# Rotary halves exchanged by ScalarE, and the last MLP granule with tokens in rows

## The diff under test

Rotary: PE's multiplication of each rotary tile by a permutation matrix (halves_swapped, five times) is gone. ACT, which copied the tile from PSUM in one instruction, now copies it in four of 32 partitions, each to the other half's partitions, and DVE multiplies that copy by the sine table; a rotary pair then takes three PSUM tiles instead of four.

End: the last granule's down projection has g as the stationary operand and the weights as the moving one, so that it comes out with tokens on partitions, one bank for each block of 128 tokens and half of the features. PE turns the residual x to token rows before (residual), ACT copies it to SBUF. Each token block is then added, multiplied by the gain, squared and summed by ACT, normed and stored by itself. PE waits for both down chunks ahead of the first product. The turning of y and the sum of squares by matmul are gone.

```diff
-    out += [columns("kv_w_a_2", 0), (SLOT, 1, k_rope, P), ("tiles", 1)]
-    out += [x for p in range(4) for x in (q_heads(p), ("tiles", 1))] + [kv_heads(c) for c in range(2)]
+    out += [columns("kv_w_a_2", 0), (SLOT, 1, k_rope, P)]
+    out += [q_heads(p) for p in range(4)] + [kv_heads(c) for c in range(2)]
...
-        y_final, out_stage = at(4096, KT, S), at(8192, TT, D)
-        OUT_PIECES = [(half, t) for half in range(2) for t in range(TT)]
+        last_gain, last_squares, out_stage, x_rows = at(4096, KT, P), at(5120, 2, S), at(8192, TT, D), at(12288, TT, D)
+        row_sums, row_means, row_stds = rstd_col[:, 4:12], small[:, 32:36], rstd_col[:, 0:4]
...
+        free_banks = [s_bank[0], s_bank[1], pt_bank, o_bank]
+
+        def out_bank(tiles, t, half):
+            last_four = [tile_bank[(tiles + q) % 4] for q in range(4)]
+            return (last_four + free_banks)[2 * t + half]
...
+            out_rows = out.rearrange("(t p) n -> p t n", p=P)
+            for t in range(TT - 1):
+                sp.wait_ge(out_vector, 2 * t + 2)
+                sp.dma_start(out_rows[:, t, :], out_stage[:, t, :]).then_inc(stored, 16)
+            for half in range(2):
+                sp.wait_ge(out_vector, 2 * TT - 1 + half)
                 cut = slice(512 * half, 512 * half + 512)
-                sp.dma_start(out.rearrange("(t p) n -> p t n", p=P)[:, t:t + 2, cut], out_stage[:, t:t + 2, cut])\
-                  .then_inc(stored, 16)
-            sp.wait_ge(stored, 16 * 4)
+                sp.dma_start(out_rows[:, TT - 1, cut], out_stage[:, TT - 1, cut]).then_inc(stored, 16)
+            sp.wait_ge(stored, 16 * (TT + 1))
...
+                    if j == 1 and first_part == KT:
+                        between()
...
+            def residual(first):
+
+                if first == 0:
+                    pe.wait_ge(std_done, stats.n)
+                    pe.wait_ge(tile_taken, tile.n - 3)
+                else:
+                    pe.wait_ge(x_rows_taken, 4)
+                for q in range(4):
+                    for n in range(4):
+                        last = nc.tensor.transpose(free_banks[q][:, P * n:P * n + P],
+                                                   x[:, 4 * (q % 2) + n, P * (first + q // 2):P * (first + q // 2) + P], ident[:])
+                    last.then_inc(x_turned, 1)
+
+            def last_granule():
+
+                def products(t, half, ks):
+                    dst, slot = out_bank(tile.n, t, half)[:], (chunk.n + half) % 2
+                    for k in ks:
+                        if t == 0 and half == 0:
+                            pe.wait_ge(g_ready, g_n.n + k + 1)
+                        a_hi, a_lo = [g[:, k, P * t:P * t + P] for g in (g_hi, g_lo)]
+                        b_hi, b_lo = [quarter_view(v, slot)[:, k, :] for v in (w_hi, w_lo)]
+                        nc.tensor.matmul(dst, a_hi, b_hi, start=(k == 0), stop=False)
+                        nc.tensor.matmul(dst, a_hi, b_lo, start=False, stop=False)
+                        last = nc.tensor.matmul(dst, a_lo, b_hi, start=False, stop=(k == 3))
+                    if ks[-1] == 3:
+                        last.then_inc(out_full, 1)
+
+                pe.wait_ge(w_split, by_vector(chunk.n + 2))
+                pe.wait_ge(w_split_pool, by_pool(chunk.n + 2))
+                for ks in ((0, 1), (2, 3)):
+                    for t in range(2):
+                        for half in range(2):
+                            if ks[0] == 0:
+                                pe.wait_ge(tile_taken, tile.n - 3 + 2 * t + half)
+                            products(t, half, ks)
+                for t in range(2, TT):
+                    for half in range(2):
+                        pe.wait_ge(x_rows_taken, 2 * t + half + 1)
+                        products(t, half, range(4))
+
+            def mlp(last=False):
                 by_feature(arrive=h_n.n, between=lambda: stat(sq[:, 0, :]))
                 h_n.n += KT
                 by_feature()
                 down()
                 for n in range(7):
                     by_feature()
-                    by_feature()
-                    down()
+                    by_feature(between=lambda: residual(0), first_part=KT) if last and n == 6 else by_feature()
+                    if last and n == 6:
+                        residual(2)
+                        last_granule()
...
-            def halves_swapped(n):
-
-                b = next_bank()
-                pe.wait_ge(rope_copied, n + 1)
-                full(nc.tensor.matmul(b[:], swap[:], rope_raw[:, n % 2, :], start=True, stop=True))
-
-            halves_swapped(0)
...
             def rotated(n, tables, others=lambda: None):
 
                 settle()
-                dve.wait_ge(rope_copied, n + 1)
+                dve.wait_ge(rope_copied, 4 * n + 4)
                 take(lambda b: V.tensor_tensor(rope_a, b[:], tables[0], ALU.mult))
+                V.tensor_tensor(rope_b, rope_raw[:, n % 2, :], tables[1], ALU.mult).then_inc(rope_used, 1)
                 others()
-                take(lambda b: V.tensor_tensor(rope_b, b[:], tables[1], ALU.mult))
+                dve.wait_ge(rope_used, n + 1)
...
+            dve.wait_ge(gain_loaded, 16)
+            for t in range(TT):
+                for half in range(2):
+                    dve.wait_ge(out_full, 2 * t + half + 1)
+                    cut = slice(512 * half, 512 * half + 512)
+                    dve.wait_ge(x_rows_taken, 2 * t + half + 1)
+                    V.tensor_tensor(out_stage[:, t, cut], out_bank(tile.n, t, half)[:], x_rows[:, t, cut],
+                                    ALU.add).then_inc(last_added, 1)
+                    dve.wait_ge(last_added, 2 * t + half + 1)
+                    V.tensor_tensor(x_rows[:, t, cut], out_stage[:, t, cut],
+                                    last_gain[:, 4 * half:4 * half + 4, :].rearrange("p a b -> p (a b)"),
+                                    ALU.mult).then_inc(last_scaled, 1)
+                    if half == 0:
+                        dve.wait_ge(row_squared, 2 * t + 1)
+                        V.tensor_scalar(row_means[:, t:t + 1], row_sums[:, 2 * t:2 * t + 1], 1.0 / D, EPS,
+                                        ALU.mult, ALU.add).then_inc(mean_ready, 1)
+                dve.wait_ge(row_std, t + 1)
+                keep_order(V.reciprocal(row_stds[:, t:t + 1], row_stds[:, t:t + 1]))
+                settle()
+                for half in range(2):
+                    dve.wait_ge(last_scaled, 2 * t + half + 1)
+                    cut = slice(512 * half, 512 * half + 512)
+                    V.tensor_scalar(out_stage[:, t, cut], x_rows[:, t, cut], row_stds[:, t:t + 1], None, ALU.mult).then_inc(out_vector, 1)
...
+                def rows_of_x(first):
+                    for q in range(4):
+                        act.wait_ge(x_turned, 2 * first + q + 1)
+                        cut = slice(512 * (q % 2), 512 * (q % 2) + 512)
+                        A(x_rows[:, first + q // 2, cut], free_banks[q][:], ACT.Copy).then_inc(x_rows_taken, 1)
+
+                def up(granule, last=False):
                     for j in range(2):
+                        if last and j == 1:
+                            rows_of_x(0)
...
+                if following:
+                    down(True, following)
+                else:
+                    rows_of_x(2)
...
-                A(rope_raw[:, n % 2, :], tile_bank[tile.n % 4][:], ACT.Copy).then_inc(rope_copied, 1)
+                if n >= 2:
+                    act.wait_ge(rope_used, n - 1)
+                for q in range(4):
+                    A(rope_raw[32 * q:32 * q + 32, n % 2, :], tile_bank[tile.n % 4][32 * (q ^ 1):32 * (q ^ 1) + 32, :],
+                      ACT.Copy).then_inc(rope_copied, 1)
...
+            for t in range(TT):
+                for half in range(2):
+                    q = 2 * t + half
+                    act.wait_ge(last_added, q + 1)
+                    if q >= 2:
+                        act.wait_ge(row_squared, q - 1)
+                    A(last_squares[:, half, :], out_stage[:, t, 512 * half:512 * half + 512], ACT.Square,
+                      accum_out=row_sums[:, q:q + 1]).then_inc(row_squared, 1)
+                act.wait_ge(row_squared, 2 * t + 2)
+                act.wait_ge(mean_ready, t + 1)
+                A(row_stds[:, t:t + 1], row_sums[:, 2 * t + 1:2 * t + 2], ACT.Sqrt, scale=1.0 / D,
+                  bias=row_means[:, t:t + 1]).then_inc(row_std, 1)
```

More of the change, by code:

```diff
@@ L167, in build @@
         ones = sb("ones", [P, P])
-        swap = sb("swap", [P, P])
         rstd = sb("rstd", [P, 2, S])
@@ L286, in build @@
         gm_ready = sem("gm_ready")
-        y_ready = sem("y_ready")
-        last_sq = sem("last_sq")
+        gain_loaded = sem("gain_loaded")
+        x_turned = sem("x_turned")
+        x_rows_taken = sem("x_rows_taken")
+        last_added = sem("last_added")
+        last_scaled = sem("last_scaled")
+        row_squared = sem("row_squared")
```

(55 more changed lines are left out.)

## The computation

```python
def apply_rope(x, ang):
    x1, x2 = jnp.split(x, 2, axis=-1)
    c, s = jnp.cos(ang), jnp.sin(ang)
    return jnp.concatenate([x1 * c - x2 * s, x2 * c + x1 * s], axis=-1)
...
h = h + jnp.square(jax.nn.relu(rmsnorm(h, norm_mlp_g[l]) @ w1)) @ w2      # w1 1024x4096, w2 4096x1024
...
return rmsnorm(h, final_norm_g)      # y * rsqrt(mean(y * y) + eps) * g
```

## Where the time went without the edit

| what | value |
|---|---|
| time, median of 3 runs (lowest to highest) | 2001.6 us (1999.96 to 2001.6) |
| the profiled execution: its own time, its span | 1999.41 us, 1997.7 us |
| busy share PE, DVE, ACT, POOL | 99%, 58%, 38%, 12% |
| chain that ended last: PE, DVE | 94%, 3% |
| DVE addition of a 128x512 PSUM tile to the residual (L1223) | 688 ns |
| ACT copy of a 128x1024 weight piece (L1921) | 1031 ns |
| granted clock of PE in all 40 slices | 0.9 or more |

### One profiled run, no edit

The page is one execution under the profiler, slowest core; times in us unless marked ns, Lnnn a source line. Parts: engine busy times, 40 slices in busy tenths (PEclk is TensorE's granted clock), DMA queues, the critical chain, the costliest instruction groups (busy, mean ns, idle before and its releaser), DMA issues.

```text
span 1997.7 us, 23016 instructions
## 1 busy us (share of the span) xinstructions
PE 1979.9 (99%) x9343; PEld 1623.4 (81%) x9343; DVE 1162.7 (58%) x1677; ACT 756.3 (38%) x1191; POOL 247.9 (12%) x189
## 2 busy tenths in 40 slices
PE   9999999999999999999999999999999999999998
PEld 7877777888888888888888888888877778888887
DVE  6665687577665656647577444443587674333334
ACT  5453554344333333533324323223443353232224
POOL 1001440000000000000001132222211012222221
PEclk9999999999999999999999999999999999999999
DMA  5322212113232322332222322323232013323321
GB/s 178 107 79 85 85 64 85 64 64 106 85 106 86 105 93 99 105 98 93 92 79 88 106 95 95 105 88 102 74 93 92 22 43 106 106 84 106 103 87 63
DMA packets 138713, 180.51 MB, mean 90 GB/s; under 512 B 9712, under 2 KB 97392, under 8 KB 138608
## 3 DMA queue, kind: packets, MB, share of 16 engines
q1 hardware_dynamic: 136720, 177.52, 27.3%
q10 hardware_dynamic: 1632, 1.51, 0.2%
q0 software_dynamic: 256, 0.02, 0.0%
HBM read 176.91 MB, written 2.10 MB: 90 GB/s over the span
## 4 chain that ended last, share of the span: by engine, by line
PE 94%; DVE 3%; issue 1%; ACT 1%; DMA 0%; POOL 0%; SPq 0%; ACTq 0%; POOLq 0%; DVEq 0%
PE bank L529 26%; PE bank L531 26%; PE bank L530 26%; PE bank L693 4%; PE bank L572 2%; PE bank L574 2%; PE bank L573 2%; PE bank L685 1%; PE bank L783 1%; PE bank L771 1%; PE bank L998 1%; DVE w_lo L1161 1%; DVE arena L1200 1%; PE bank L775 0%; DVE h_lo L1177 0%
## 5 line engine op out<-in xcount | busy, mean ns | idle before, releaser
L529 PE MATMUL bank<-h_hi,w_hi 128*128 128x512 f32 x1384 | 546.3, 395 | 0.0
L531 PE MATMUL bank<-h_hi,w_lo 128*128 128x512 f32 x1384 | 539.0, 389 | 0.0
L530 PE MATMUL bank<-h_lo,w_hi 128*128 128x512 f32 x1384 | 538.7, 389 | 0.0
L1921 ACT ACTIVATE w_hi<-raw 128x1024 fp32r<-128x1024 f32 (+2 forms) x335 | 331.2, 1031 | 507.6 <-PE bank L531 452.2
L529 PE MATMUL bank<-g_hi,w_hi 128*128 128x512 f32 (+1 forms) x972 | 377.1, 388 | 1.4 <-issue 0.7
L531 PE MATMUL bank<-g_hi,w_lo 128*128 128x512 f32 (+1 forms) x972 | 371.8, 383 | 0.0
L530 PE MATMUL bank<-g_lo,w_hi 128*128 128x512 f32 (+1 forms) x972 | 371.4, 382 | 0.0
L499 POOL TENSOR_TENSOR w_lo<-raw,w_hi 128x1024 fp32r<-128x1024 f32 (+1 forms) x75 | 181.9, 2426 | 1491.5 <-ACT w_hi L1921 1491.5
L1161 DVE TENSOR_TENSOR w_lo<-raw,w_hi 128x1024 fp32r<-128x1024 f32 (+2 forms) x258 | 308.9, 1221 | 60.2 <-ACT w_hi L1921 59.5
L1223 DVE TENSOR_TENSOR resid<-bank,resid 128x512 f32<-128x512 f32 x287 | 194.2, 688 | 224.9 <-PE bank L531 224.3
L529 PEld LDWEIGHTS bank<-h_hi,w_hi 128*128 128x128 f32 x1384 | 259.8, 188 | 56.3 <-issue 3.2
(11 more groups left out here) (244 smaller groups left out, 1794.6 us busy)
## 6 DMA issues: line engine op xcount, KB each, us to landing
raw<-w SPq DMA_DIRECT2D x64, 1024.0 KB, 5.2
raw<-w_up SPq DMA_DIRECT2D x22, 1024.0 KB, 5.1
raw<-a_w_in SPq DMA_DIRECT2D x16, 1024.0 KB, 5.3
raw<-w_in SPq DMA_DIRECT2D x11, 1024.0 KB, 5.3
raw<-w_down SPq DMA_DIRECT2D x11, 1024.0 KB, 5.0
raw<-w_mkv SPq DMA_DIRECT2D x8, 1024.0 KB, 5.2
raw<-a_w_out SPq DMA_DIRECT2D x8, 1024.0 KB, 5.0
raw<-w_out SPq DMA_DIRECT2D x4, 1024.0 KB, 5.1
```

What stands on the lines that cost most here:

```text
L529: nc.tensor.matmul(dst, a_hi, b_hi, start=(k == 0), stop=False)
L530: nc.tensor.matmul(dst, a_hi, b_lo, start=False, stop=False)
L531: last = nc.tensor.matmul(dst, a_lo, b_hi, start=False, stop=(k == n - 1))
L1921: A(hi, src, ACT.Copy).then_inc(w_hi_done, 1)
```

## Expected

PE was taken to bound the kernel at both places, with DVE close behind in the rotary stage. The terms -3.3, +8.3 and -4.6 us summed to +0.4 us, so 2002 us, range 1998 to 2007.

## Measured

New time over old: 1.0023, so close to no change.

| | before | after |
|---|---|---|
| median | 2001.33 us (1999.56 to 2001.93, 20 runs) | 2005.16 us (2002.31 to 2007.01, 20 runs) |
| ratio after to before | | 1.0023, 95% interval 1.0017 to 1.0028 |
| profiled execution: its time, its span | 1999.41 us, 1997.7 us | 2006.49 us, 2004.7 us |
| mean granted clock over that span | 1.000 | 0.995 |
| PE products of the last granule, first start to last end | 21.9 us (1964.93 to 1986.86) | 24.3 us (1974.74 to 1999.07) |

The change makes the kernel slower: by 3.8 us between the medians (0.19%), 0.23% by the ratio above, whose interval reaches down to 0.17%. The profiled execution of after lies high in its range and that of before low in its own, so the 7.0 us between the two spans are more than the 3.8 us between the medians.

What follows compares the result with a forecast made beforehand.

Steps and rivals of the forecast that it cites:

- three terms: Whole kernel: rotary stage -3.3 us, later start of the last granule's products +8.3 us, end of the kernel -4.6 us.
- this wait: Last granule: PE waits for both down chunks, idle some 4.7 us; with the residual's turns, products start 8.3 us later.
- a rival: Last granule: idle 4.7 us may drop PE to 1.2 GHz; with smaller rotary gain 2007 us; slower by over 0.2%: 0.24.
- rotary gain: Rotary stage: 5.3 us of PE work and wait go, DVE becomes the bound and takes back a part; gain 3.3 us.
- The tail: After PE's last product: final computation about 3.3 us, then a 2.9 us store; 6.2 us for 10.8, 4.6 less.
- The thirty-two turns of the residual: Last granule, ahead of the products: 1.8 us for 16 before the last up tile, 1.8 us for 16 in the wait.

## Review

### Why the prediction was right or wrong

The forecast was 2002 us, practically no change, and the chance given to slower by over 0.2% was 0.24. The kernel took 2005.16 us against 2001.33 us. That is inside the stated range, but at the line between "no change" and "slower" (0.19% between the medians, a ratio of 1.0023 with an interval from 1.0017 to 1.0028). The sum behind the forecast came to +0.4 us, and that was not right: of its three terms two held, one was far too large, and one cost stood outside it. The range held because it had been drawn out to 2007 us for just that cost.

**The main cause: PE waits for both down chunks before its first product of the last granule.** The forecast had this wait, from the buffer that the second down chunk shares with the last up chunk: products 8.3 us later, 4.7 us of it idle. The trace has 8.35 us and 4.68 us. With the end part alone the kernel took 2006.68 us against 2000.45 us. With the same end, and the products of the first down chunk put ahead of the wait for the second, it took 1999.69 us. Those 7.0 us, 6.0 when the two traces are compared from the same instruction just ahead of the rotary stage on, are the wait and what it does to the clock, and more than the whole loss of 3.8 us.

**The clock was counted as a rival and belonged in the sum.** The forecast said that the idle 4.7 us may drop PE to 1.2 GHz, and that with a smaller rotary gain this would end at 2007 us. That rival is what came: the profiled execution took 2006.5 us. The row behind it (a mean granted clock of 0.80 where PE did nothing) was the right one. In the trace after, the granted clock is 0.50 for 4.9 us behind the wait; the 96 products took 24.3 us against 21.9 us. With 20 unread products in the wait the clock stayed at 1.00 and the end part took 2004.6 us in place of 2006.68 us: about 2 us are the clock's (2.1 by the medians, 1.8 by the traces). The Trainium skill, "TensorE: Matmul & The Clock Gate", Part 1, has the array's clock halved by a gate that follows how busy PE has lately been; by that rule the slow products follow from the idle time and not from the token layout, and the filled wait agrees.

**The rotary gain was the step that failed.** The forecast took 3.3 us from five exchanges of 0.9 us and a wait of 0.8 us, with DVE as the new bound taking back a part. The trace has 0.6 us, and alone the rotary part took 2000.45 us, the same as the kernel before on that chip. ACT's four copies take 2.43 us where one took 0.60, DVE waited 1.0 us for them, and its next addition took 1.94 us beside a POOL subtraction, against 0.93 us. So the low half of the second query chunk was late, PE stood 2.0 us, and nine products took 3.8 us where 2.0 are enough at the full clock; a later wait for DVE grew by 0.9 us. These three are 4.6 of the 5.3 us. That PE would wait for DVE was right; that one delay of it on one chunk could cost most of the gain, about as much through the clock as through the wait, was not seen, and DVE did not become the bound of the stage: PE was busy all of the 17.5 us behind that. With that low half moved ahead of DVE's rotary addition, the rotary part gained 2.6 us (1997.69 us against 2000.32 us), near the 3.3 us forecast. For the 1.94 us the Trainium skill, "SBUF — State Buffer", "SBUF: two separate sides", says that a DVE instruction with two SBUF inputs and a GpSimd instruction that reads SBUF take a shared pair of ports in turn, so that one waits for the other. The trace agrees in this: the addition with two SBUF inputs began at 1480.37, POOL was busy from 1480.32 to 1481.76, and the addition ended at 1482.31, 0.55 us behind POOL, where an operation of this kind and size takes 0.68 us alone. That the ports are the reason wasn't tested here.

**The tail was right, and a little small.** From PE's last product to the end the forecast had 6.2 us for 10.8, a gain of 4.6; the trace has 5.6 us, a gain of 5.2. The two last scalings, which read SBUF, took 0.88 us together; in the kernel before, four such scalings out of PSUM took 2.86 us on DVE. The thirty-two turns of the residual took about what was forecast, 1.8 us for each sixteen.

By the profiled executions the forecast's terms were -3.3, +8.3, 0 and -4.6, +0.4 us in all; measured were -0.6 (rotary), +8.35 (start of the products), +2.4 (the products themselves, by the clock) and -5.2 (tail), +4.95 us. The difference of the medians, 3.8 us, is smaller: the twenty executions of after run from 2002.3 us at a mean granted clock of 0.998 to 2007.0 us at 0.995, and the profiled one was at 0.995. So the clock seems not to fall as often in each; only one of them has a trace.

### What to carry to other kernels

Where PE is the bound, price an idle stretch of PE as its length plus the slow products behind it, here 4.7 us and about 2 us, and order the products so that those whose operands are there come first. When work is taken off PE and given to engines that also prepare the weights, look at which preparation it now stands ahead of: one low half begun 3.4 us earlier turned a gain of 0.7 us into 2.7 us by the traces, and of nothing into 2.6 us by the medians. A tail is gained only as far as its own engines keep up: with PE's products of the last granule started some 5 us earlier and at the full clock, DVE's chain set the end, and the tail was 6.4 us in place of 5.6. Where the spread of the times is as wide as the effect, compare traces from one and the same instruction ahead of the change.

### What the runs showed of the hardware that was not expected

- A wait of 2.0 us was enough for PE's clock to fall to the 1.2 GHz level for nine products, in the traces of the whole change and of the rotary part alone. Waits of 0.4, 0.9 and 1.4 us, in the trace of the rotary part with DVE's low half moved ahead, left it at 1.00.
- It doesn't fall each time. All seven traces have the same PE wait of 2.1 us near 231 us, far from the change. The granted clock from 235 to 240 us was 1.00 in the trace of before and in that of the rotary part with the low half moved ahead, and 0.57 to 0.82 in the other five; these are the rows of before and of the whole change:

```profile
235.00:240.00 5.00, 4.52 (x25) 3.47 (x24) 4.83 (x8) 4.28 (x12) 2.58 (x5) 1.00 0.46 175
235.00:240.00 5.00, 5.00 (x23) 3.51 (x22) 3.56 (x7) 2.42 (x6) 0.88 (x2) 0.62 0.51 195
```

- This fits the spread of before (1999.4 to 2001.9 us), and it is part of the 2.06 us that the trace after had lost ahead of the change; how much each such place adds to the spread wasn't separated.
- ACT's copy of 32 partitions by 512 took 590 ns, that of 128 by 512 took 598 ns.
